# Output stages by token group: four channel tiles projected per group of 384 tokens, with norm, residual and next input done per group

### Which function is being tuned?

```python
def rms_norm(x, g):
    xf = x.astype(jnp.float32)
    y = xf * lax.rsqrt(jnp.mean(xf * xf, axis=-1, keepdims=True) + EPS)
    return (y * g.astype(jnp.float32)).astype(x.dtype)
...
    for l in range(DEPTH):
        shift, scale, gate = ada_mod(cond, w_mod[l], b_mod[l])
        h = rms_norm(x, g_pre[l]) * (1.0 + scale) + shift
        # y: mixer_ab (l = 0) or mixer_c (l = 1) of h; both end in  y @ w_out
        x = x + gate * rms_norm(y, g_post[l])
```

### What was edited?

Channel tiles 0-3 are still projected over all tokens. Tiles 4-7 are projected for one group of 384 tokens at a time, in units of 24 matmuls, so their weights are loaded and split once for each of the three groups: a stage has 32 units of weights where it had 16. Squares are added elementwise, on GpSimd for tiles 0-3 and on VectorE for tiles 4-7, and TensorE sums only the result over the channels. When a group's projections are done, its norm, residual and (layer 0) next input, or (layer 1) its transposes and stores, are issued between the next group's units. In layer 0 GpSimd also adds the squares of the new x. The gate weights go through the common slots, and the gate and q products of the first two groups stand between the last group's sum and spread. The next input h has a place of its own (`H2HI`, `H2LO`), and mLSTM tiles move to where the first h was.

```diff
     prm_in = sem("lru_params_loaded")
+    EPSB = sb("eps", [P, 1])
     zone = bottom[0]
+    H2HI = sb("h2_hi", [P, KC, T], F32R)
+    H2LO = sb("h2_lo", [P, KC, T], F32R)
+    rest = bottom[0]
...
+    def project_group(pe, pair, slot, bank, g, hi, lo, k0=0, start=True, stop=True, ready=None, middle=None):
+
+        pe.wait_ge(w_lo, pair * 2 + slot + 1)
+        for k in range(KC):
+            if ready:
+                ready(k)
+            if middle and k == KC // 2:
+                middle()
+            for m, (w, h) in enumerate(((WHI, hi), (WHI, lo), (WLO, hi))):
+                ins = pe.matmul(bank, w[:, slot, k * P:(k + 1) * P], h(k0 + k)[:, g * JW:(g + 1) * JW],
+                                start=start and k == 0 and m == 0, stop=stop and k == KC - 1 and m == 2)
+        return ins
+
...
-    gate_zone = [zone + 2 * KC * T * 4 - 3 * KC * P * 4]
-    GWR = sb("gate_w_raw", [P, KC * P], at=gate_zone)
...
+    def outputs(l, w_out, seq0, next_tiles, y_stored=None):
+
+        WIDE, PER = 4, KC - 4
+        UNITS = 2 * WIDE + 2 * PER * NJ
+        PARTS, W0, G0 = PER * NJ, WIDE * l, NJ * l
+        BANKS, YB, XB = (6, 0, 1) if l == 0 else (5, 1, None)
+        yhi_in, ylo_in, low = ((H2HI, H2LO), (HHI, HLO), h_at) if l == 0 else ((HHI, HLO), (H2HI, H2LO), zone)
+        z = [rest]
+        OUT = sb(f"out_{l}", [P, WIDE, T], at=z)
+        OUTG = sb(f"out_group_{l}", [P, PER, JW], at=z)
+        ACC = sb(f"square_sums_{l}", [P, T], at=z)
+        SQ = sb(f"out_squares_{l}", [P, NJ, JW], at=z)
+        STD = sb(f"inverse_std_{l}", [P, 2, NJ], at=z)
+        XR = sb(f"residual_{l}", [P, KC, T], at=[low])
+        HN = sb(f"normed_{l}", [P, KC, T], at=[low + KC * T * 4])
+        ORDER = (4, 5, 6, 7, 0, 1, 2, 3)
+        BY_POOL = () if l == 0 else (5, 7, 1, 3)
+        BY_DVE = tuple(k for k in ORDER if k not in BY_POOL)
...
+            def source(u):
+                if u >= UNITS:
+                    return next_tiles[u - UNITS]
+                o, half = (u // 2, u % 2) if u < 2 * WIDE else (WIDE + (u - 2 * WIDE) // 2 % PER, u % 2)
+                return out_tile(w_out, half, o * P)
+
+            def load_residual(g):
+
+                projected(sp, *seq(base(g) - 2))
+                sp.dma_start(XR[:, :, cols(g)], x_dram.rearrange("k p t -> p k t")[:, :, cols(g)]).then_inc(residual_in[g], 16)
+
+            def store_x(g):
+                residual(sp, g, ORDER[-1])
+                sp.dma_start(x_dram.rearrange("k p t -> p k t")[:, :, cols(g)], XR[:, :, cols(g)]).then_inc(x_out, 16)
...
+            for u in range(2, UNITS + (len(next_tiles) if next_tiles else 0)):
+                w_load(sp, *seq(u), source(u))
+                for g in range(NJ - 1):
+                    if u == base(g) + 2:
+                        load_residual(g)
+                    if l == 0 and u == base(g) + 9:
+                        store_x(g)
+                    if l == 1 and base(g) + 9 <= u < base(g) + 9 + NJ:
+                        store_rows(3 * g + u - base(g) - 9)
+            load_residual(NJ - 1)
...
+            for o in range(1, WIDE):
+                pool.wait_ge(wide_out, W0 + o + 1)
+                if o > 1:
+                    pool.wait_ge(wide_added, (WIDE - 1) * l + o - 1)
+                pool.tensor_tensor(ACC[:], ACC[:], SQ[:].rearrange("p j n -> p (j n)"), ALU.add).then_inc(wide_added, 1)
+            for g in range(NJ):
+                for k in BY_POOL:
+                    if k == BY_POOL[0]:
+                        pool.wait_ge(residual_in[g], 16 * (l + 1))
+                    pool.wait_ge(scaled, KC * (G0 + g) + ORDER.index(k) + 1)
+                    pool.tensor_tensor(XR[:, k, cols(g)], out_part(g, k), XR[:, k, cols(g)], ALU.add).then_inc(x_pool, 1)
+                if l == 0:
+                    for k in range(1, KC):
+                        m = (KC - 1) * g + k - 1
+                        pool.wait_ge(x_sq, KC * g + k + 1)
+                        if m:
+                            pool.wait_ge(x_added, m)
+                        pool.tensor_tensor(ACC[:, cols(g)], ACC[:, cols(g)], SQ[:, 1 + m % 2, :], ALU.add).then_inc(x_added, 1)
 
...
-            def add_squares(o, j, start=False, stop=False):
-
-                pe.wait_ge(piece_ready, o * NJ + (j + 1))
-                pe.matmul(PX[32 * j:32 * j + 32, 1, 0:JW], ONES[:, 0:32], PIECE[:], start=start, stop=stop
-                          ).then_inc(piece_used, 1)
...
+            def sums(bank, g):
+                for j in range(NJ):
+                    ins = pe.matmul(PX[:, bank, j:j + 1], ACC[:, g * JW + j * P:g * JW + (j + 1) * P], ONES[:, 0:1],
+                                    start=True, stop=True, skip_group_check=True)
+                return ins
+
+            def spread(bank, which):
+                for j in range(NJ):
+                    ins = pe.matmul(PX[:, bank, j * P:(j + 1) * P], STD[:, which, j:j + 1].to_broadcast([P, P]), IDENT[:],
+                                    start=True, stop=True, skip_group_check=True)
+                return ins
+
+            def sum_y(g):
+                pe.wait_ge(part_added, PARTS * l + PER * (g + 1))
+                if g:
+                    pe.wait_ge(scaled, KC * (G0 + g))
+                sums(YB, g).then_inc(y_summed, 1)
+
+            def spread_y(g):
+                pe.wait_ge(y_rstd, G0 + g + 1)
+                spread(YB, 0).then_inc(y_spread, 1)
+
+            def sum_x(g):
+                pe.wait_ge(x_added, (KC - 1) * (g + 1))
+                if g:
+                    pe.wait_ge(h_arg, KC * g)
+                sums(XB, g).then_inc(x_summed, 1)
+
+            def spread_x(g):
+                pe.wait_ge(x_rstd, g + 1)
+                spread(XB, 1).then_inc(x_spread, 1)
...
+            def within(u):
+
+                for g in range(NJ - 1):
+                    c = u - base(g)
+                    if c == 1:
+                        spread_y(g)
+                    if l == 0 and c == 5:
+                        sum_x(g)
+                    if l == 1 and c in (5, 6):
+                        turn_alone(3 * g + 2 * (c - 5))
+
+            def after(u):
+                for g in range(NJ - 1):
+                    c = u - base(g)
+                    if c == 0:
+                        sum_y(g)
+                    if l == 0 and c == 5:
+                        spread_x(g)
+                    if l == 1 and c == 5:
+                        turn_alone(3 * g + 1)
+
+            for u in range(2 * WIDE):
+                o, half = u // 2, u % 2
+                if half == 0 and o >= 2:
+                    pe.wait_ge(wide_out, W0 + o - 1)
+                project(pe, *seq(u), o % 2, yhi, ylo, k0=half * KC, start=half == 0, stop=half == 1,
+                        ready=(lambda k: pe.wait_ge(y_lo, 2 * KC * l + k + 1)) if o == 0 else None)
+            for u in range(2 * WIDE, UNITS):
+                n, half = (u - 2 * WIDE) // 2, u % 2
+                if half == 0:
+                    if n < BANKS:
+                        pe.wait_ge(wide_out, W0 + 3 + n // 3)
+                    else:
+                        pe.wait_ge(part_out, PARTS * l + n - BANKS + 1)
+                project_group(pe, *seq(u), bank_of(n), n // PER, yhi, ylo, k0=half * KC, start=half == 0, stop=half == 1,
+                              middle=lambda: within(u)).then_inc(w_used, 1)
+                after(u)
+            last = NJ - 1
             if l == 0:
-                squares_pe(pe, 1)
-                spread_pe(pe, 2)
-                pe.wait_ge(gw_lo, 1)
-                for k in range(KC):
-                    pe.wait_ge(h_lo, KC + k + 1)
-                    for m, (w, h) in enumerate(((GWH, HHI), (GWH, HLO), (GWL, HHI))):
-                        for j in range(NJ):
-                            ins = pe.matmul(PS[:, 1, j, 0:JW], w[:, k * P:(k + 1) * P], h[:, k, j * JW:(j + 1) * JW],
-                                            start=k == 0 and m == 0, stop=k == KC - 1 and m == 2)
-                ins.then_inc(gates_done, 1)
+                def gates_part(g, ready):
+                    return project_group(pe, *seq(UNITS), PS[:, 1, g, 0:JW], g, h2hi, h2lo, ready=ready)
+
+                def q_part(g, middle=None):
+                    return project_group(pe, *seq(UNITS + 1), PS[:, 0, g, 0:JW], g, h2hi, h2lo, middle=middle)
+
+                pe.wait_ge(part_out, PARTS * (l + 1) - 1)
+                for g in range(NJ - 1):
+                    pe.wait_ge(h_lo, KC * (g + 2))
+                    gates_part(g, None)
+                    if g == 0:
+                        sum_y(last)
+                    q_part(g, (lambda: spread_y(last)) if g == 0 else None)
+                sum_x(last)
+                spread_x(last)
+                pe.wait_ge(part_out, PARTS * (l + 1))
+                gates_part(last, lambda k: pe.wait_ge(h_lo, KC * (last + 1) + k + 1)).then_inc(w_used, 1)
+                q_part(last).then_inc(w_used, 1)
             else:
```

(195 more changed lines are left out.)

271 lines of the change are left out of this document (132 added, 139 removed).

### What did one profiled run look like?

How to read it: one execution, slowest core, us unless ns; L and a number is a source line. 1 busy time by engine, 2 the same in 40 slices (tenths; PEclk the granted TensorE clock), 3 DMA queues, 4 the chain that set the end, 5 groups by cost and what they waited for, 6 DMA issues and landing times. The chain is left out here.

```text
span 2337.9 us, 29542 instructions
## 1 busy us (share of the span) xinstructions
PE 2167.5 (93%) x12325; PEld 2021.7 (86%) x12325; DVE 1073.2 (46%) x1482; ACT 604.8 (26%) x650; POOL 116.5 (5%) x103
## 2 busy tenths in 40 slices
PE   5799898999999999489999999999999999989996
PEld 3778787899989899288999999999999998979894
DVE  4757575586674000775243434343343435360003
ACT  2355555322214111522111212111111111141112
POOL 0022222100000000100000000000000000000001
PEclk7699999999989999799999999999999999989997
DMA  6611111323352113213122221313122221251104
GB/s 210 163 46 41 56 41 52 118 78 122 129 206 73 40 36 108 90 45 105 33 81 62 72 62 31 103 28 102 41 73 61 82 53 52 52 209 43 39 18 162
DMA packets 187959, 188.13 MB, mean 80 GB/s; under 512 B 36699, under 2 KB 165211, under 8 KB 185683
## 3 DMA queue, kind: packets, MB, share of 16 engines
q1 hardware_dynamic: 171618, 174.29, 23.7%
q0 software_dynamic: 3680, 12.29, 1.5%
q10 hardware_dynamic: 12560, 0.12, 0.3%
HBM read 151.24 MB, written 35.29 MB: 80 GB/s over the span
## 5 line engine op out<-in xcount | busy, mean ns | idle before, releaser
L120 PE MATMUL psum_groups<-h_hi,w_hi 128*128 128x384 f32 x2304 | 545.2, 344 | 24.2 <-DVE h_lo L393 6.7
L120 PE MATMUL psum_groups<-h_lo,w_hi 128*128 128x384 f32 x2304 | 528.8, 337 | 0.0
L120 PEld LDWEIGHTS psum_groups<-h_hi,w_hi 128*128 128x128 f32 x2304 | 414.1, 190 | 38.6 <-issue 23.1
L120 PE MATMUL psum_groups<-h_hi,w_lo 128*128 128x384 f32 x1920 | 440.1, 337 | 0.0
L120 PEld LDWEIGHTS psum_groups<-h_lo,w_hi 128*128 128x128 f32 x2304 | 415.3, 189 | 0.0
L105 DVE TENSOR_TENSOR w_lo<-w_raw,w_hi 128x1024 fp32r<-128x1024 f32 x128 | 157.9, 1234 | 428.3 <-ACT w_hi L101 422.3
L120 PEld LDWEIGHTS psum_groups<-h_hi,w_lo 128*128 128x128 f32 x1920 | 346.4, 190 | 0.0
L101 ACT ACTIVATE w_hi<-w_raw 128x1024 fp32r<-128x1024 f32 x128 | 135.0, 1055 | 335.7 <-PE psum_groups L120 169.3
L120 PE MATMUL psum_groups<-y_hi,w_hi 128*128 128x384 f32 x768 | 180.9, 344 | 8.5 <-DVE h_hi L1153 8.5
L1752 DVE SCALAR_TENSOR_TENSOR state<-state,head_decay,psum_extra 128x257 f32<-128x257 f32 x112 | 54.1, 483 | 291.5 <-PE psum_groups L1486 289.5
L120 PE MATMUL psum_groups<-y_hi,w_lo 128*128 128x384 f32 x768 | 175.5, 337 | 0.0
(11 more groups left out here) (262 smaller groups left out, 2299.6 us busy)
## 6 DMA issues: line engine op xcount, KB each, us to landing
w_raw<-in_w_in_o SPq DMA_DIRECT2D x64, 512.0 KB, 4.5
w_raw<-in_w_in_e SPq DMA_DIRECT2D x32, 512.0 KB, 5.8
w_mod_rest<-in_w_mod SPq DMA_DIRECT2D x8, 1536.0 KB, 7.8
x_scratch<-xT SPq DMA_DIRECT2D x2, 4608.0 KB, 16.1
y_scratch<-mixed_y POOLq DMA_DIRECT2D x16, 576.0 KB, 5.7
h_hi<-y_scratch SPq DMA_DIRECT2D x8, 1152.0 KB, 8.9
h_lo<-y_scratch SPq DMA_DIRECT2D x8, 1152.0 KB, 16.4
xT<-x_scratch SPq DMA_DIRECT2D x2, 4608.0 KB, 14.0
```

The lines of the kernel that those rows point to most:

```text
L120: ins = pe.matmul(PS[:, group, j, 0:JW], w[:, slot, k * P:(k + 1) * P], h(k0 + k)[:, j * JW:(j + 1) * JW], start=start and k == 0 and m == ...
```

### How fast was the old version?

| | |
|---|---|
| time, median of 3 runs | 2336.94 us (2328.97 to 2343.11) |
| profiled execution, its span on the core | 2337.9 us |
| TensorE matmul busy | 2167.5 us (93%) |
| VectorE / ScalarE / GpSimd busy | 1073.2 / 604.8 / 116.5 us |
| mean granted TensorE clock | 0.950 |
| weight tile of layer 1's output stage, issue to landing, 12 loads between 2090 and 2280 us | 3.9 us median for 512.0 KB |

### What happened to the run time?

Change in run time: -2.4%.

The median of four runs each fell from 2340.03 us (2328.97 to 2345.96; the first three of them have the median 2336.94) to 2284.16 us (2283.15 to 2286.65): ratio 0.9762, 95% interval 0.9733 to 0.9792. The predicted 2264 us was 20 us too low; the range of 2238 to 2296 us holds the measured time.

The account below looks back on a forecast made before the run. TensorE was taken to set the end around both output stages. Layer 0's boundary 45 and stream 10, layer 1's tail 23 and stream 5, less 10 for stalls, gave 73 us, so 2264 us; range 2238 to 2296.

Parts of the forecast that it names:

- Layer 1's tail: Behind layer 1's last tile to the kernel's end, 41.0 us: one group of three stays, about 18 us, so 23 gained.
- The streams: Both stages' projections: without square sums layer 0 gains about 10 us, layer 1 about 5; 10 given back for stalls.
- VectorE's 27 us of work per group: Splits, sums, scaling, adds and next input for tiles 4-7, against TensorE's 34 us per group: should nearly fit.
- stalls: In the short units of tiles 4-7, whose weights are loaded and split three times: 10 us given back.
- counter-case: Load, two splits and waits pace 48 short units at 6.1 us, not 4.3: 2340 us or above; same 0.05, slower 0.05.
- Layer 0's boundary: Behind layer 0's last tile to the first q product's end: 33 us instead of 78, so 45 gained.

### Why was the prediction right in direction and 20 us off?

**The main cause of the measured outcome** is work taken from behind the last projection matmul. Before, norm, residual and what follows were done for all 1152 tokens after it; now two of three groups are done while TensorE still projects. In layer 1 the tail fell from 40.8 to 18.9 us and the stream from 222.8 to 213.5; with that stage alone put back the kernel took 2313.64 us instead of 2284.16, with stream and tail at 223.9 and 39.6 us, so for layer 1 this is shown. In layer 0 the stretch from the last projection to layer 1's k product fell from 81.9 to 59.4 us; that is read from the two traces, since layer 0's stage was not put back.

**Layer 1's tail**, forecast at 18 us from one group's share of the former steps: 18.9 us. Right, in mechanism and size.

**The streams**, forecast to gain 15 us and to give 10 back: the net of 5 was about right (3.1), its parts were not. The square sums inside a stream of the kernel before are 21 and not 18 (seven tiles of three, 0.76 us each: 16.0 us); that was a miscount. Layer 1 gained 9.3 us after transposes and sums. Layer 0 lost 6.2: its matmuls alone would take about 202 us (101.8 for channel tiles 0-3, projected over all tokens, and 24 short units, each half a channel tile for one group of 384 tokens, at 4.17), and it took 228.5. The prediction set VectorE's 27 us of work per group against TensorE's 34, saw room, and put 10 us down for stalls. The 27 us were nearly right (VectorE was busy 28.4 us in such a stretch); too small was the price of the engines' waiting for each other: layer 0 gave back 22 us (16.0 won from the square sums, 6.2 lost in all) where 4 and 10 had been forecast. The prediction's counter-case, 6.1 us for each short unit, came about halfway true in layer 0, where 24 of them took 126.7 us, 5.3 each; in layer 1 they took 110.4, 4.6 each. With GpSimd's square sums cut to 8 of 384 columns, layer 0 up to the k product took 12.2 us less. VectorE's two-operand adds of tiles 0-3 fell from 0.750 to 0.554 us and the splits from 1.439 to 1.226, TensorE's own wait for GpSimd's sum fell from 4.6 to 1.6 us, and TensorE had a higher mean granted clock (1.00 and 0.96 instead of 0.96 and 0.92); that run does not separate the three. The Trainium skill's page "SBUF — State Buffer", section "Who interferes with whom", says that only the port pair shared by VectorE and GpSimd contends, as an exclusive lock; by its section "SBUF: two separate sides", a VectorE operation with two SBUF inputs takes part in it against a GpSimd operation that reads SBUF. The trace agrees in which instructions stretch: in the last group, inside GpSimd's adds, VectorE's residual adds took 0.91 us instead of 0.55, and the scalings between them, which read one operand from PSUM, kept 0.54.

**Layer 0's boundary** is the step that failed: "What remains I put at 33 us instead of 78: 45 gained." To the end of q it was nearly right, 38 us instead of 78. But the sum stopped at the end of q, and q's end was not on the path. What was on it are the gate rows, which the gate product yields for all heads: their copy out of PSUM came 38.3 us behind the last projection matmul instead of 65.3, and these 27.0 us are what the change won here. Behind the gate product VectorE computes the scalars of all heads from the gate rows, with the splits of the next weights behind that in its order; from the copy of the gate rows to the copy of the second head's q this took 79.9 us before and 84.6 after. Before, the q product ran in that time; done ahead of the gate rows' end, it left TensorE a wait of 21.5 us where there had been 3.9. So of the 45 us only 22.5 came, the 27.0 less 4.6. Two runs show it. With q copied out first and k's weights loaded early, k's wait fell to 5.7 us, a wait of 11.8 us came up behind it, and the stretch was 79.8 us. With k's weights loaded early and q put back behind the gate product the stretch was 78.6 us and the kernel took 2276.65 us, within the spread the same as the 2274.80 with q copied out first. The 4.6 us between 84.6 and 79.9 come from k's weights, which were loaded ahead of the mLSTM before and now stood behind the gate rows' transfers in the queue: VectorE began on the gate rows 15.5 us after their copy, and 10.9 to 11.0 before and in both runs with the early load. That this chain itself sets the end is read from the same length in three orders of q; no run shortened it.

**Not foreseen: the mLSTM**, 11.5 us shorter with the same work. The change moved layer 1's input h in SBUF, and the products that make the mLSTM's value rows (v products), whose stationary operand it is, went from 283 to 276 ns a matmul. With the small tiles moved so that h's distance from the weights was again a multiple of 16384 bytes, they took 283 ns and the mLSTM 9.1 us more. Most of this part of the gain, 6 to 9 us by the spread of other traces, is shown to be a matter of places, not of the new order.

**Still open:** the 4.3 us ahead of layer 0's output stage, where the code is the same. The kernel before began the stage at 713.5 us, and five kernels that have the new order and the same tiles up to there began it between 714.3 and 717.9, so 3.6 of the 4.3 us can lie between traces of the same work. The kernel with moved tiles began it at 704.0, and the kernel before with 64 bytes between h and the weights at 707.9; why places should count there was not followed up. Also not tried: the waits of ScalarE and VectorE for each other in layer 0's units, which remain without GpSimd's share.

The account: 73 us forecast, minus 22.5 at the boundary, minus 1.1 in the tail, minus 1.9 in the streams, plus 11.5 in the mLSTM, minus 4.3 ahead of it, make the measured 54.7.

### What carries over to other kernels?

When work is moved ahead to fill a hole, follow the path on to the next place where TensorE waits on something that the work had been covering; a product that hid another engine's chain is no gain when it is done early. An engine budget by lengths of single instructions holds only if nothing stretches them and if the engine's order lets it run, so where a second elementwise engine is brought in beside the first, take the lengths with both running. And a difference in a stretch whose code did not change is worth a look at where its tiles lie before it is booked to the change.

### What did the runs show of the hardware?

In this kernel the rate of small matmuls depends on where the tiles lie in SBUF. The v products (128x128 stationary, 256 columns moving) took 283 ns with h 81920 bytes below or 16384 bytes above the high part of the weights, 279 with 64 bytes added to the former, and 276 at 18752 bytes. From one start to the next it was about 0.120 us in the kernel before and 0.113 in that after, or some 11 us over the 1728 matmuls (three forms of 576). Whether the distance or the weights' own address does it, and by which property, was not separated. VectorE's split of 1024 columns took 1.23 us alone and up to 1.88 us beside GpSimd's adds, its residual add of 384 columns 0.55 alone and 0.91 to 1.37; its scaling with one operand in PSUM kept 0.54 beside them.
